# First recurrent step ahead of the sparse keys, last key tile normed after the recurrence

### What does this kernel compute?

```python
# recurrent, for each of 4 chunks, causal within the chunk
dmat = b[..., :, None] - b[..., None, :] + ic[..., None, :]
inter = b + m_prev[..., None]
m_t = jnp.maximum(inter, dmat.max(axis=-1))
sw = jnp.exp(dmat - m_t[..., None]) * jnp.einsum('bhntk,bhnsk->bhnts', qc, kc)
s_inter = jnp.exp(inter - m_t)
num = einsum(sw, vc) + s_inter[..., None] * einsum(qc, c_prev)
den = sw.sum(axis=-1) + s_inter * einsum(qc, n_prev)
h = num / jnp.maximum(jnp.abs(den), jnp.exp(-m_t))[..., None]
...
# sparse keys and values
kv = jnp.einsum('btr,rc->btc', _rms(s_ckv, kv_norm_g), w_kv_up)
sk = _rope(_rms(kv[:, :, 0], sk_g), cos, sin)
sv = kv[:, :, 1]
```

### What was edited?

It sets `spread_u(0)` and the diagonals of step 0 behind the output-gate projection (`mo`), runs `maxima(0)`, the exponentials of step 0 and its weighted values in front of the keys' squares, moves the root of the keys behind the product of step 0, norms the last key tile behind the last denominators, and gives the banks of the transposes and of `kvup` other numbers.

```diff
 # TensorE, after token_group("mo")
+                def spread_u(n):          # moved from ahead of the steps
+                    claim(6 + n % 2)
+                    pe.wait_ge(*L("diag_ready", 4 * n + 4))
+                    nc.tensor.matmul(PS[6 + n % 2][:, :], ONES[:, :], DG, start=True, stop=True
+                                     ).then_inc(L("ub_ready"), 1)
+                    release[6 + n % 2] = L("ub_taken", n + 1)
+                spread_u(0)
-                to_features(iq, 2, (6, 7), ...)
+                to_features(iq, 2, (7, 5), ...)
-                to_features(sq, 4, (5, 6, 7, 0), ...)
+                to_features(sq, 4, (1, 2, 3, 4), ...)
-                token_group(f"L{li}kvup", (5, 6, 7, 0), k_per=2, n_k=2, hi=CKVH, lo=CKVL)
+                token_group(f"L{li}kvup", (5, 7, 0, 6), k_per=2, n_k=2, hi=CKVH, lo=CKVL)
...
-                spread_u(0)               # ahead of the steps
 # ScalarE
                 root("dq", squares=False)
+                act.wait_ge(*L("u_ready", 1))
+                diagonal(0)               # moved from behind the query copies
                 chunk(seg("mo") + 4)
...
+                step_exponentials(0)      # waits darg_ready, 4 Exp on DM and 1 on ARG
+                weighted_values(0)        # 4 copies of VEXT scaled into VW
                 chunk(seg("kvup") + 1)
                 # sk_raw copies, square("sk"), sv copies
-                root("sk", squares=False)
-                act.wait_ge(*L("rk_ready", 1))
-                scale_keys(0)
                 for n in range(NT):
-                    # exponentials of step n
+                    if n:
+                        step_exponentials(n)
...
                     if n < NT - 1:
-                        # weighted values of step n
+                        if n:
+                            weighted_values(n)
                         act.wait_ge(*L("kt_ready", n + 1))
                         run(KTM, PS[1][:, :], ACT.Copy, L("ktm_copied"))
                         diagonal(n + 1)
+                    if n == 0:
+                        root("sk", squares=False)
+                        act.wait_ge(*L("rk_ready", 1))
+                        scale_keys(0)
                     act.wait_ge(*L("swt_ready", n + 1))
                     run(SWT, PS[6 + n % 2][:, :], ACT.Copy, L("swt_copied"))
 # VectorE
-                dve.wait_ge(*L("tr_ready", 5))
-                sk_tables = rope_tables(row("sk_g"))
-                squares(S_HEADS, "sk", keep=RSK)
...
+                maxima(0)
+                dve.wait_ge(*L("tr_ready", 5))
+                sk_tables = rope_tables(row("sk_g"))
+                squares(S_HEADS, "sk", keep=RSK, root=False)
                 for n in range(NT):
-                    maxima(n)
                     if n:
+                        maxima(n)
                         total(n - 1)
                         state(n - 1)
                     # wait pex_ready, ms_ready; DM times scores -> sw_ready
                     if n:
                         denominators(n - 1)
-                    dve.wait_ge(*L("k_scaled", 8 * n + 8))
-                    norm_tile(TA, n, None, sk_tables, "sk")
+                    if n == 0:
+                        ask_root("sk", RSK)
+                    if n < NT - 1:
+                        dve.wait_ge(*L("k_scaled", 8 * n + 8))
+                        norm_tile(TA, n, None, sk_tables, "sk")
...
                 total(NT - 1)
                 denominators(NT - 1)
+                dve.wait_ge(*L("k_scaled", 8 * NT))
+                norm_tile(TA, NT - 1, None, sk_tables, "sk")
                 squares(4, "h")
```

More of the change, by code:

```diff
@@ L594, in layer @@
                     release[b] = L("mo_ready", n + 1)
+                def spread_u(n):
[5 more added lines that the diff above has]
+                spread_u(0)
                 pe.wait_ge(*L("iq_turned", 1))
-                to_features(lambda n, f: TB[:, n, 256 + f * P:256 + (f + 1) * P], 2, (6, 7),
+                to_features(lambda n, f: TB[:, n, 256 + f * P:256 + (f + 1) * P], 2, (7, 5),
                             L("tr_ready"), lambda f: L("tr_copied", f + 3))
@@ L601, in layer @@
                 pe.wait_ge(*L("sq_normed", 1))
-                to_features(lambda n, f: TA[:, n, f * P:(f + 1) * P], 4, (5, 6, 7, 0), L("tr_ready"),
+                to_features(lambda n, f: TA[:, n, f * P:(f + 1) * P], 4, (1, 2, 3, 4), L("tr_ready"),
                             lambda f: L("tr_copied", f + 6))
                 pe.wait_ge(*L("ckv_low", 2))
-                token_group(f"L{li}kvup", (5, 6, 7, 0), k_per=2, n_k=2, hi=CKVH, lo=CKVL)
-                for n, b in enumerate((5, 6, 7, 0)):
+                token_group(f"L{li}kvup", (5, 7, 0, 6), k_per=2, n_k=2, hi=CKVH, lo=CKVL)
+                for n, b in enumerate((5, 7, 0, 6)):
                     release[b] = L("sk_raw", n + 1)
@@ L627, in layer @@
                 pe.wait_ge(*L("v_ready", NT))
[L628 to L634, removed]
-                spread_u(0)
                 for n in range(NT):
@@ L1262, in layer @@
                 root("dq", squares=False)
[L1263 to L1272, removed]
                 def diagonal(n):
@@ L1282, in layer, with step_exponentials, weighted_values @@
                 diagonal(0)
+                chunk(seg("mo") + 4)
+                for n, b in enumerate((1, 2, 3, 4)):
+                    run(MO[:, n, :], PS[b][:, :], ACT.Sigmoid, L("mo_ready"), scale=RTOK[:, n:n + 1])
+                if li:
+                    act.wait_ge(S("x_saved"), 16 * KD)
+                for f in range(2):
+                    take((7, 5)[f], IQT[:, f, :], T, f + 3)
+                take(0, IKT[:, :], T, 5)
+                for f in range(4):
+                    take((1, 2, 3, 4)[f], SQT[:, f, :], T, f + 6)
+                def step_exponentials(n):
+                    act.wait_ge(*L("darg_ready", n + 1))
+                    for h in range(M_HEADS):
+                        x = DM[:, h * P:(h + 1) * P]
+                        run(x, x, ACT.Exp, L("pex_ready"), bias=RMAX[:, 4 * n + h:4 * n + h + 1])
+                    run(ARG[:, 20 * n:20 * n + 20], ARG[:, 20 * n:20 * n + 20], ACT.Exp, L("pex_ready"))
+                def weighted_values(n):
+                    act.wait_ge(*L("pex_ready", 5 * n + 5))
+                    if n:
+                        act.wait_ge(*L("cl_ready", n))
+                    for h in range(M_HEADS):
+                        run(VW[:, h * 129:(h + 1) * 129], VEXT[:, n, h, :], ACT.Copy, L("vw_ready"),
+                            scale=ARG[:, 20 * n + h:20 * n + h + 1])
+                step_exponentials(0)
+                weighted_values(0)
                 chunk(seg("kvup") + 1)
-                for n, b in enumerate((5, 6, 7, 0)):
+                for n, b in enumerate((5, 7, 0, 6)):
                     run(TA[:, n, :], PS[b][:, :], ACT.Copy, L("sk_raw"))
@@ L1316, in layer @@
                     if n < NT - 1:
-                        act.wait_ge(*L("pex_ready", 5 * n + 5))
                         if n:
[L1319 to L1322, removed]
+                            weighted_values(n)
                         act.wait_ge(*L("kt_ready", n + 1))
@@ L1627, in ask_root, with squares @@
                         then(V.reciprocal(RSH[:, 0:n], RSH[:, 0:n]))
-                def squares(h, name, keep=None):
+                def squares(h, name, keep=None, root=True):
                     for n in range(NT):
@@ L1635, in squares @@
                                         ALU.add).then_inc(L("square_used"), 1)
-                    ask_root(name, keep)
+                    if root:
+                        ask_root(name, keep)
                 def low_halves(banks, hi, lo, index, sem, gain=None):
```

### What does the profiler show before the change?

How to read it: one execution, slowest core, us unless ns; L and a number is a source line. 1 busy time by engine, 2 the same in 40 slices (tenths; PEclk the granted TensorE clock), 3 DMA queues, 4 the chain that set the end, 5 groups by cost and what they waited for, 6 DMA issues and landing times.

```text
span 3134.4 us, 38487 instructions
## 1 busy us (share of the span) xinstructions
PE 3001.7 (96%) x14046; PEld 2457.6 (78%) x14046; DVE 1502.6 (48%) x2461; ACT 629.4 (20%) x1418; POOL 1991.4 (64%) x2041
## 2 busy tenths in 40 slices
PE   7988989999999998989999999999999999999998
PEld 6866777888887876667878888788878888888886
DVE  6677873633333786875453333366431221223543
ACT  3255332110001326433110000000011111221000
POOL 6755444777777775434577777687766555555775
PEclk9999999999999999999999999999999999999999
DMA  4321211433323332212333333333333223222332
GB/s 140 97 72 57 65 51 61 131 94 94 99 90 97 119 95 64 58 54 61 101 98 97 94 96 97 93 91 95 100 94 101 74 81 94 81 79 69 96 99 74
DMA packets 87065, 274.64 MB, mean 88 GB/s; under 512 B 10384, under 2 KB 11024, under 8 KB 86928
## 3 DMA queue, kind: packets, MB, share of 16 engines
q1 hardware_dynamic: 85392, 270.71, 28.3%
q10 hardware_dynamic: 1536, 2.10, 0.3%
HBM read 266.48 MB, written 4.19 MB: 86 GB/s over the span
## 4 chain that ended last, share of the span: by engine, by line
PE 86%; DVE 10%; ACT 2%; issue 1%; DMA 0%; SPq 0%; POOL 0%; DVEq 0%; ACTq 0%
PE PS L446 57%; PE PS L495 14%; PE PS L739 3%; PE PS L747 3%; DVE MSK L1921 2%; PE PS L798 1%; DVE SMALLS L1920 1%; DVE MS L1967 1%; PE PS L1018 1%; PE PS L786 1%; PE PS L459 1%; PE PS L775 1%; PE PS L993 0%; PE PS L985 0%; ACT TB L1128 0%
## 5 line engine op out<-in xcount | busy, mean ns | idle before, releaser
L408 POOL TENSOR_TENSOR POOL_C<-POOL_C 128x1 f32<-128x1 f32 x538 | 126.4, 235 | 1075.1 <-PE PS L446 581.6
L416 POOL TENSOR_TENSOR WL<-RAW,WH 128x512 fp32r<-128x512 f32 (+2 forms) x538 | 793.6, 1475 | 9.9
L446 PE MATMUL PS<-XNH,WH 128*128 128x512 f32 x1752 | 693.6, 396 | 7.7 <-DVE EA L2086 3.0
L446 PE MATMUL PS<-XNL,WH 128*128 128x512 f32 x1752 | 684.4, 391 | 0.0
L413 POOL TENSOR_TENSOR WL<-RAW,WH 128x512 fp32r<-128x512 f32 x420 | 573.4, 1365 | 35.0
L409 POOL TENSOR_SCALAR WH<-RAW 128x1024 fp32r<-128x1024 f32 (+3 forms) x538 | 537.2, 999 | 0.4 <-issue 0.3
L446 PE MATMUL PS<-XNH,WL 128*128 128x512 f32 x1752 | 434.1, 390 | 0.0
L446 PEld LDWEIGHTS PS<-XNH,WH 128*128 128x128 f32 x1752 | 329.5, 188 | 82.4 <-issue 7.7
L446 PEld LDWEIGHTS PS<-XNL,WH 128*128 128x128 f32 x1752 | 329.5, 188 | 70.8 <-issue 2.6
L446 PEld LDWEIGHTS PS<-XNH,WL 128*128 128x128 f32 x1752 | 327.5, 187 | 69.3 <-POOL WL L416 0.5
L495 PE MATMUL PS<-WH,XNH 128*128 128x512 f32 x704 | 280.0, 398 | 5.3 <-ACT VEXT L1128 2.9
(11 more groups left out here) (373 smaller groups left out, 4531.5 us busy)
## 6 DMA issues: line engine op xcount, KB each, us to landing
RAW<-w_oslot SPq DMA_DIRECT2D x56, 512.0 KB, 3.6
RAW<-w_L0ffn SPq DMA_DIRECT2D x44, 512.0 KB, 3.6
RAW<-w_L1ffn SPq DMA_DIRECT2D x44, 512.0 KB, 3.6
RAW<-w_od SPq DMA_DIRECT2D x32, 512.0 KB, 3.6
RAW<-w_epg SPq DMA_DIRECT2D x16, 512.0 KB, 3.7
RAW<-w_eug SPq DMA_DIRECT2D x16, 512.0 KB, 3.6
RAW<-w_eout SPq DMA_DIRECT2D x16, 512.0 KB, 3.6
RAW<-w_ovc SPq DMA_DIRECT2D x16, 512.0 KB, 3.6
```

Of the source, the lines that this page charges most:

```text
L408: nc.gpsimd.tensor_tensor(POOL_C[:, 1:2], POOL_C[:, 0:1], POOL_C[:, 0:1], ALU.add)
L416: nc.gpsimd.tensor_tensor(WL[:, half, at_:w], RAW[:, slot, at_:w], WH[:, half, at_:w].bitcast(F32), ALU.subtract).then_inc(S("weights_spli ...
L446: mm = nc.tensor.matmul(bank, w[:, slot, k * cols:(k + 1) * cols], x[:, k0 + k, :], start=first and j == 0 and w is WH and x is hi, stop=l ...
```

### How long did it take before?

| | |
|---|---|
| time, median of 3 (range) | 3140.37 us (3139.71 to 3142.13) |
| profiled execution | 3136.2 us, span 3134.4 us |
| busy share | PE 96%, DVE 48%, ACT 20%, POOL 64% |
| chain that ended last | PE 86%, DVE 10%, ACT 2% |
| layer 0: scores of step 0 on PE | 199.00 to 200.05 us |
| layer 0: value copies on ACT end | 200.41 us |
| layer 0: maxima of step 0 on DVE | 202.46 to 207.77 us |
| layer 0: maxima of step 1 on DVE | 216.21 to 219.34 us |
| layer 0: value products of step 0 on PE begin | 213.31 us |
| a copy of 128x512 by ACT, four diagonals by ACT | 0.57 us, 1.26 us |
| twelve products of half of a key chunk, from 221.65 us | 2.76 us |
| the same at the last step, from 256.23 us | 4.36 us |
| mean granted clock, 251.70 to 261.77 us | 0.83 |

### What happened to the run time?

The edit hardly moved the run time (-0.24%).

The changed kernel takes 3133.11 us (median of nine runs, 3126.18 to 3137.89) against 3139.71 us (median of nine, 3134.88 to 3144.33): a ratio of 0.9976 with a 95% interval of 0.9966 to 0.9987. That is 6.6 us faster where 16 were forecast, and 1.1 us outside the stated range. The profiled execution after, 3137.89 us, happens to be the slowest of the nine, so the two traces are compared by stretches, and totals are taken from the medians.

A forecast was written before the change was run, and what follows sets the result against it. TensorE was taken to bound the stretch, standing idle twice a layer for VectorE. Gains of 4, 2.6 and about 1.4 us made 8 us a layer, 16 in both: 3124 us, range 3117 to 3132.

The forecast's parts named there:

- the last key tile: Before the last step's value products: 3.37 us idle shrinks to about 0.8, gain 2.6; last key products gain about 1.4.
- the other 4 us a layer: First recurrent step, run before the keys: value products start near 209 us instead of 213.3, counted as 4 us.
- the way to a slower kernel: Before the up-projection: later bank 6 idles TensorE over 4 us, its clock halves; about 3150 us, chance of slower 0.06.
- The rest of that sum: After value copies (200.4 plus 2.1): key turn 0.6, diagonals 1.3, load 1.3, root and reciprocal 0.7, scalings 2.0, copy 0.6.
- One side remark: First step: its product needs only the score matmuls, said to be done near 201 us.
- what follows, it said, moves along: After the counted gains in each layer: what follows is a VectorE chain and moves along; no loss charged.
- the 8 us a layer of the forecast: Each layer: 4 us from the early first step, plus 2.6 and about 1.4 from the last key tile.

### Why was the prediction wrong?

The direction was right, the size was not: 16 us were forecast, 8 in each layer, and 6.6 came.

**The main cause of the measured gain is the last key tile alone.** Norming it behind the last denominators, with nothing else changed, gave 3131.77 us against 3139.05 (ratio 0.9981), as much as the whole change (0.9976, interval 0.9966 to 0.9987). The forecast said 4 us a layer for it: the wait before the last value products from 3.37 us to about 0.8, and the clock held in the last key products. The wait measured 0.92 us, the twelve key products behind it took 2.85 us up to the next group where they had taken 4.42, and alone the edit put TensorE 2.7 and 3.6 us ahead behind the recurrence in the two layers. This term was nearly right.

**The step that failed is the other 4 us a layer, which the forecast gave to the early first step (the maxima and exponentials run ahead of the sparse keys).** Without the last-tile part it made no difference: 3137.69 us, ratio 0.9999 (0.9990 to 1.0008). The wait it aimed at did go, 6.58 us before the first turned weights, and those come 3 us sooner. Two prices were missed.

The first is the up-projection. The forecast charged 2.1 us because its bank 6 is only free after the first maxima's second pass. That delay measured 2.3 us, but TensorE stood idle for 4.5 us there, and its granted clock then fell (mean 0.79 between 185.5 and 193.6 us, 1.00 before), so that the 48 products took 12.65 us instead of 11.17. The price was 3.8 us. The forecast had named this idle and this fall of the clock as the way to a slower kernel, and left them out of its sum. The rest of that sum held: the first value products came at 210.5 us, counted as in the kernel before, where 209 was forecast, and the 1.5 us between match what the 48 products lost to the clock. (One side remark does not add up: the score products, done at 200.05 us before, were put near 201 us, though the forecast's own delay of 2.1 us makes that 202.2; they came at 203.0, and the sum did not use them.)

The second is the next step. The forecast had no term for it; what follows, it said, moves along. But the root moved behind the first product makes the first key tile late, one operation of the tile then lay under a GpSimd weight split (1.46 us instead of 0.40), and VectorE was still at the tile when the second step's maxima could have begun: about 0.5 us lost. The maxima then ran into GpSimd's split of the next weight chunk, which took their small operations from 0.16 to 0.88 and 1.23 us, so they took 4.9 us instead of 3.1. TensorE waited 3.55 us there instead of 1.18, its clock fell again, and twelve key products took 4.00 us instead of 2.76. The 3 us were gone by the second step's turned weights (0.3 and 1.3 us later than before in the two layers). In layer 1 a split met the fourth step's maxima as well, and that took another 2.4 us.

The Trainium skill, "SBUF — State Buffer", section "Who interferes with whom", says that a VectorE instruction with two SBUF inputs contends with a GpSimd instruction that reads SBUF, and that reductions never do. Layer 0 agrees: there the slowed operations of the maxima are tensor_tensor on two SBUF inputs and end within 0.02 us of the GpSimd operation that they lay under, while a reduction of the kernel before that lay under a split took 0.69 us as everywhere. In layer 1 a tensor_scalar on four elements, with one input, took 1.02 us under a split, so in this case a second input was not needed.

**What shows that the bank stood behind the loss:** with the whole change kept, and the up-projection's banks dealt out so that bank 6 is needed by its second half only, the kernel took 3120.54 us (ratio 0.9944, 0.9930 to 0.9957). The wait before the up-projection fell to 0.74 us, its clock held, the second maxima ended just ahead of the split, and TensorE was 7.9 and 8.1 us ahead behind the recurrence. That these are the 8 us a layer of the forecast is in part luck: with the other banks the up-projection was not 2.1 us late, as the forecast had charged, the first value products began 7.0 us sooner and not 4, and about 3 us of that were lost again in later steps, where the forecast lost nothing. Moving the first key tile into the second step instead freed the maxima (TensorE's wait there 1.2 us), but two tiles in a row then held up that step's value products by 4.5 us, and the time was 3137.97 us.

Not shown apart: the bank wait and the second step's stall. With the other banks the first turned weights came 4.9 and 5.1 us sooner than in the changed kernel, 10 of the 12.6 us between the two medians (10 by the two ratios), but the earlier start also moved the second maxima out of the split's way, and no run kept the one without the other and without a new wait.

### What carries over to other kernels?

When work is pulled forward, look up which buffer it reads and who needs that buffer next: here, with all else kept, the bank numbers alone decided between 3133.11 and 3120.54 us. Price a new wait of TensorE as the wait plus, for the dearer case, the slower products behind it, as the rows of the same trace show them, and then follow the moved work one step further, to what it now runs beside. A part of a change that is worth nothing can hide behind one that works (the early first step alone took 3137.69 us, the last key tile alone 3131.77, against 3139.05), so measure the parts alone.

### What did the runs show of the hardware?

In layer 0 of the kernel before and of the changed one, TensorE's waits of 3.37, 3.55, 4.49 and 6.58 us were each followed by products at 1.2 GHz. In three groups of equal products this cost 1.2 to 1.6 us on top of the wait (4.00 and 4.36 us against 2.76, 12.65 against 11.17). The length of the wait alone did not decide it: with the early first step alone, waits of 3.51 and 2.07 us in layer 1 left the products behind them at 2.4 GHz (granted clock 1.00 behind both), while in layer 1 of the changed kernel a wait of 2.07 us was followed by products at 1.2 GHz (eight score products 2.07 us instead of 1.16). VectorE operations on four elements a partition took up to 1.25 us, against 0.16, when they fell under a weight split of GpSimd; in the kernel before this hit the first step's maxima (1.25 and 1.11 us), in the changed one the second step's (0.88 and 1.23 us), so half a microsecond of lateness grew into a stall of 2.4 us (3.55 less 1.18).
